# Expert rows read in one piece, tokens read by TensorE with a stride, one semaphore per expert stage, and idle products between the stages

## The chip, the cores and the metric

One NeuronCore of a Trainium2 chip (trn2) runs the kernel. The metric is the device time of one execution in microseconds (us), as the median of several runs. Engines: TensorE (PE in the profile; its weight loads are PEld), VectorE (DVE), ScalarE (ACT), GpSimd (POOL) and SyncE (SP), which issues nearly all transfers to the 16 DMA engines.

## The reference

256 latent tokens and 256 context tokens of 1024 channels pass through two layers, all in float32. Layer 0 mixes tokens with a bidirectional RWKV-7 scan, layer 1 with a gMLP whose spatial gate works on chunks of 128 positions. After each mixer comes a mixture of 16 experts (1024 to 512 to 1024), of which each latent token uses two:

```python
for i in range(DEPTH):                              # DEPTH = 2
    h_lat = ada_norm(x_lat, norm1_g[i], sh1, sc1)
    o_lat = rwkv7_bidir(...) if i == 0 else chunk_sgu(...)
    x_lat = x_lat + gt1 * o_lat
    h_lat = ada_norm(x_lat, norm2_g[i], sh2, sc2)
    x_lat = x_lat + gt2 * moe_ffn(h_lat, w_router, router_bias, ex_w_gate[i], ex_w_up[i], ex_w_down[i])
return rms_norm(x_lat, final_g)

def moe_ffn(h, w_router, router_bias, w_gate, w_up, w_down):
    ...                                             # gates: top 2 of the best of 4 expert groups
    for e in range(N_EXPERTS):                      # 16
        he = jax.nn.silu(t @ w_gate[e]) * (t @ w_up[e])
        out = out + gates[:, e:e + 1] * (he @ w_down[e])
    return out.reshape(shp)
```

## The kernel before

**Layout.** One SBUF tensor, `arena`, is cut by hand. Activations are kept transposed, channels on partitions. Weights stream through a ring of six slots of 16 KB per partition (2 MB each). The order of the work on each engine is written out by hand, as one instruction list for each, and semaphores tie the lists together.

**RWKV part (about 215 to 600 us).** `ITEMS` are eight chunks of 128 tokens: items 0 to 3 are context, 4 to 7 latent (`lat(n)`). For item n+2 VectorE runs `sums` (scans of the log decays, and `KTn = icl * ka + 1 - ka` in eight `tensor_scalar` operations, line 1078) and `tildes`; ScalarE runs `low_rank_out` (sixteen sigmoids for item n+3), `exps` and `n_out`. A triangular system is solved step by step by `eliminate` (lines 331 and 334), the first steps on POOL (`begin`), the rest on VectorE (`blocks_in`). `blocks_out` (line 1117) is a VectorE transpose that feeds POOL; it reads pairs of equal elements and writes single elements 32 columns (128 B) apart. The transposes of `blocks_in` at line 1129 write pairs of neighbours, at line 1131 they work on contiguous data. TensorE multiplies pairs of chunks (`pairs`, `n_pairs`, `values`, `from_state`) and forms the bonus sums, eight products with two columns (line 1814).

**Expert part, `moe(l)` on each engine (about 607 to 906 us and 1157 to 1411 us).** Experts are taken in pairs, 64 places for each. For a pair, TensorE gathers its tokens by a product with a selection matrix (`gather`, line 1942: eight output tiles of two accumulated products; the stationary tile is a piece of `h2tok`), ScalarE copies them to `xs`, TensorE multiplies by the gate and up weights (line 1968, two experts side by side in the array), VectorE forms `he`, TensorE transposes it (line 1977) and multiplies by the down weights (line 1986), VectorE copies the result to `ye`, and `scatter` (line 1951) adds it back, spread over the waits of the next pair. A float32 product is two instructions in the profile, so a gather is 32 loads and 32 matmuls.

The last pairs are for tokens that overflow the 64 places of an expert: up to `MORE` further pairs, as many as the routing asks for. With these inputs layer 0 has one further pair and layer 1 none, so there are 17 pairs.

**Loads.** `stage(j, i)` in `experts(l)` on SP waits until the pair before has used stage j (0 gate, 1 up, 2 down) and then fetches the two experts' weights into the same two ring slots. A partition p gets rows p, 128 + p, ..., each 2 KB (gate, up) or 4 KB (down) long in DRAM. Only the first pair's gate weights have a place of their own, `ahead[0:2]`. For a further pair all six loads count on one semaphore, and each of its stages waits for all six:

```python
expert_pair(l, Q, i + PAIRS, lambda j: pe.wait_ge(more_in[l], i * 96 + 96))
```

Of the kernel before, what the change touches and what calls it, by code (L numbers as in the profile page):

```python
# [6 lines left out]
ACT = mybir.ActivationFunctionType  # L7
# [3 lines left out]
P = 128  # L11
# [25 lines left out]
def build(nc, A, out):  # L37
    ctx = ExitStack()
    with ctx:
# [3 lines left out]
        ARENA = 53200  # L43
# [28 lines left out]
        ones = keep(P)  # L72
        xT = keep(KT, T)
# [5 lines left out]
        epsc = keep(4)  # L79
        tie = keep(16)  # L80
# [104 lines left out]
        ysq = Nr[0].rearrange("p h t -> p (h t)").rearrange("p (t d) -> p t d", d=D)  # L185
# [11 lines left out]
        giveT = mx(PAIRS, T)  # L197
# [5 lines left out]
        ahead = [arena[:, mx.at + UNIT * e:mx.at + UNIT * (e + 1)] for e in range(2)]  # L203
        uT = gm(VG, T)
        vtok = gm(NT, HALF)
        wsT = mx(VG, P)
# [5 lines left out]
        modrow1 = ye.rearrange("p (a b) -> p a b", b=512)  # L212
# [9 lines left out]
        c_in, c_T, dve_made = sem("c_in"), sem("c_transposed"), sem("dve_zeros_and_selector")  # L222
# [9 lines left out]
        g2_in = sem("g2_in")  # L232
# [10 lines left out]
        g_r, f_r = sem("factors32_placed"), sem("factors64_placed")  # L243
# [5 lines left out]
        wo_in, ln_in = sem("wo_in"), sem("lnx_in")  # L249
# [18 lines left out]
        more_in = [sem(f"moe{l}_more_weights") for l in range(2)]  # L268
# [25 lines left out]
        def landings(n):  # L294

            elsewhere = sum(1 for at in U_EX if n >= at + RING and (n - at) % RING < 2)
            return 16 * (FIRST_LOADS[n % RING] + n // RING - 1 - elsewhere)
# [7 lines left out]
        NI = len(ITEMS)  # L305
        LAT0, LAST0 = 4, 6
# [40 lines left out]
        def _(sp):  # L347
# [53 lines left out]
            sp.dma_start(lng, A["rw_lnx_g"][0].partition_broadcast(P)).then_inc(ln_in, 16)  # L401
            sp.dma_start(lnb, A["rw_lnx_b"][0].partition_broadcast(P)).then_inc(ln_in, 16)

            sp.wait_ge(q3_mm, 2 * (LAST0 + 1 - LAT0))
            sp.dma_start(g2, A["rw_g2"][0]).then_inc(g2_in, 16)

            def experts(l):

                src = [A["ex_w_gate"][l].rearrange("(i e) (k p) f -> i e p k f", p=P, e=2),
                       A["ex_w_up"][l].rearrange("(i e) (k p) f -> i e p k f", p=P, e=2),  # L410
                       A["ex_w_down"][l].rearrange("(i e) (k p) f -> i e p k f", p=P, e=2)]
# [6 lines left out]
                def first_gate():  # L418
                    if l == 1:
                        sp.wait_ge(v_ln, 8)  # L420
                        sp.wait_ge(sp_mm, VG)
                        for e in range(2):
                            fetch(0, e, 0, ahead_in, ahead[e])
                        return
                    sp.wait_ge(q3_ev, 2 * (NI - LAT0))
# [1016 lines left out]
        def _(pe):  # L1442
# [677 lines left out]
```

## Time and profile before

| | |
|---|---|
| median of 3 runs | 1434.73 us (1429.76 to 1438.31) |
| profiled execution | 1429.92 us, its span 1428.0 us |
| busy: TensorE / weight loads / VectorE / ScalarE / POOL | 1299.6 / 850.6 / 448.9 / 337.4 / 184.1 us |
| transfers | 320.30 MB, 224 GB/s over the span |
| granted TensorE clock, mean | 0.953 of 2.4 GHz |

The span is the time from the first to the last instruction of the profiled execution. Busy times are sums over it; a matmul's end is modelled, so TensorE shows as busy for most of the time in any case, and what it waits for is read from its timeline and from the chain of waits.

### The profile page before, as it was taken

To read this page: it belongs to the slowest core of one execution; us is meant where nothing else is said; L and a number is where in the kernel's file an instruction comes from. 1 tells how busy PE (TensorE), PEld (TensorE's weight loads), DVE (VectorE), ACT (ScalarE), POOL (GpSimd) and SP (SyncE) were. 2 spreads that over 40 slices of the span, in tenths; PEclk is the share of its full clock that TensorE was granted. 3 is DMA by queue.
4 is the path that set the end of the run, shared out by engine and by line. 5 is a ranking of instruction groups with operands and counts; after the bars stand their busy time and mean duration, and the time that the engine had idled before them with its cause. 6 is when DMAs were issued, how large, how long until landed. Compare 5 with 4: busy or idle time off the path is not lost.

```text
span 1428.0 us, 23887 instructions
## 1 busy us (share of the span) xinstructions
PE 1299.6 (91%) x10402; PEld 850.6 (60%) x10402; DVE 448.9 (31%) x909; ACT 337.4 (24%) x608; POOL 184.1 (13%) x403
## 2 busy tenths in 40 slices
PE   6699999988999999899999995899999989999896
PEld 4355346878889899854444443487448864444444
DVE  2501445659987556430000001200043140000003
ACT  4211144577746321310000000221020121000001
POOL 1000007655565410000000000000000000000000
PEclk9899999999899889899999998999999979999999
DMA  9974011000000403939999996993489609999991
GB/s 331 334 265 150 0 59 61 2 3 3 3 2 3 149 17 119 353 119 376 395 396 394 394 393 259 398 372 123 170 300 396 240 12 339 394 393 393 395 396 71
DMA packets 140873, 320.30 MB, mean 224 GB/s; under 512 B 6961, under 2 KB 8289, under 8 KB 140273
## 3 DMA queue, kind: packets, MB, share of 16 engines
q1 hardware_dynamic: 140288, 318.79, 60.5%
q8 instruction: 71, 1.16, 0.3%
q0 software_dynamic: 64, 0.07, 0.1%
q10 hardware_dynamic: 432, 0.14, 0.0%
q14 instruction: 18, 0.14, 0.0%
HBM read 317.94 MB, written 1.05 MB: 223 GB/s over the span
## 4 chain that ended last, share of the span: by engine, by line
PE 62%; DMA 19%; DVE 6%; POOL 4%; SPq 4%; issue 3%; ACT 2%; ACTq 0%; DVEq 0%; POOLq 0%
DMA arena<-in_ex_w_up 14%; PE psum L1968 12%; PE psum L1446 9%; PE psum L2043 4%; PE psum L1550 4%; PE psum L2080 4%; PE psum L1580 3%; PE psum L1986 3%; SPq L416 3%; POOL arena L334 2%; PE psum L1645 2%; PE psum L1461 2%; POOL arena L331 2%; PE psum L1613 2%; PE psum L1942 2%
## 5 line engine op out<-in xcount | busy, mean ns | idle before, releaser
L1968 PE MATMUL psum<-arena 128*64 128x512 f32 x1088 | 247.8, 612 | 34.4 <-DMA arena<-in_ex_w_up 18.9
L1968 PEld LDWEIGHTS psum<-arena 128*64 128x64 f32 x1088 | 81.1, 140 | 191.9 <-issue 161.7
L1446 PE MATMUL psum<-arena 128*128 128x128 f32 (+2 forms) x560 | 130.3, 393 | 1.5 <-DVE arena L1002 1.5
L1986 PE MATMUL psum<-arena 128*64 128x512 f32 x544 | 120.5, 595 | 4.5 <-ACT arena L841 2.3
L1372 DVE TENSOR_TENSOR arena<-arena,psum 128x512 f32<-128x512 f32 x17 | 11.7, 688 | 335.1 <-PE psum L1968 335.1
L1446 PEld LDWEIGHTS psum<-arena 128*128 128x128 f32 x560 | 86.2, 191 | 42.4 <-issue 36.8
L331 POOL TENSOR_TENSOR arena<-arena 128x58 f32<-128x58 f32 (+16 forms) x181 | 81.8, 452 | 81.3 <-DVE arena L1117 67.8
L334 POOL TENSOR_TENSOR arena<-arena 128x58 f32<-128x58 f32 (+16 forms) x181 | 85.5, 473 | 14.2
L1986 PEld LDWEIGHTS psum<-arena 128*64 128x64 f32 x544 | 41.5, 137 | 74.3 <-issue 74.3
L1942 PEld LDWEIGHTS psum<-arena 128*128 128x128 f32 x544 | 67.5, 206 | 15.1 <-issue 14.4
L1942 PE MATMUL psum<-arena 128*128 (+1 forms) x544 | 70.6, 293 | 3.3 <-DVE arena L1340 2.9
L1951 PE MATMUL psum<-arena 128*128 (+1 forms) x272 | 67.9, 386 | 4.0 <-DVE arena L1374 4.0
L1374 DVE COPY arena<-psum 128x1024 f32<-128x1024 f32 x17 | 20.8, 1225 | 156.8 <-PE psum L1986 156.8
L1550 PE MATMUL psum<-arena 128*128 128x512 f32 x128 | 58.4, 610 | 10.4 <-DVE arena L1002 10.4
L2043 PE MATMUL psum<-arena 128*128 128x256 f32 x256 | 57.9, 391 | 5.1 <-DMA arena<-in_sg_w_in 5.1
L1951 PEld LDWEIGHTS psum<-arena 128*128 128x128 f32 x272 | 48.2, 190 | 22.6 <-issue 11.4
L837 ACT COPY arena<-psum 128x1024 f32<-128x1024 f32 x17 | 17.2, 1012 | 180.4 <-PE psum L1942 180.4
L1580 PE MATMUL psum<-arena 128*128 128x512 f32 x128 | 57.9, 601 | 0.0
L2043 PEld LDWEIGHTS psum<-arena 128*128 128x128 f32 x256 | 50.3, 197 | 12.6 <-issue 5.4
L2080 PE MATMUL psum<-arena 128*128 128x256 f32 x256 | 55.4, 379 | 0.0
L2080 PEld LDWEIGHTS psum<-arena 128*128 128x128 f32 x256 | 48.6, 190 | 6.5
L1136 DVE TENSOR_TENSOR arena<-psum,arena 128x1024 f32<-128x1024 f32 x32 | 38.0, 1217 | 45.6 <-PE psum L1613 45.4
(296 smaller groups left out, 1654.3 us busy)
## 6 DMA issues: line engine op xcount, KB each, us to landing
arena<-in_ex_w_gate SPq DMA_DIRECT2D x34, 2048.0 KB, 17.9
arena<-in_ex_w_up SPq DMA_DIRECT2D x34, 2048.0 KB, 19.2
arena<-in_ex_w_down SPq DMA_DIRECT2D x34, 2048.0 KB, 19.1
arena<-in_w_mod SPq DMA_DIRECT2D x24, 2048.0 KB, 12.0
arena<-in_sg_w_in SPq DMA_DIRECT2D x8, 2048.0 KB, 19.7
arena<-in_sg_w_out SPq DMA_DIRECT2D x4, 2048.0 KB, 21.3
arena<-in_rw_wk SPq DMA_DIRECT2D x2, 2048.0 KB, 20.3
arena<-in_rw_wv SPq DMA_DIRECT2D x2, 2048.0 KB, 8.8
```

The costliest lines, as they stand in the source:

```text
L331: eng.tensor_tensor(t, bc(Lc[:, j, j + 1:NB], 1, [P, k, r]), Z[:, 0:k, j:j + 1].broadcast_to([P, k, r]), ALU.mult).then_inc(el, 1)
L334: eng.tensor_tensor(Z[:, 0:k, j + 1:NB], Z[:, 0:k, j + 1:NB], t, ALU.add).then_inc(el, 1)
L416: sp.dma_start(s.rearrange("p (k f) -> p k f", f=src[j].shape[-1]), src[j][i, e]).then_inc(done, 16)
L1446: mm = pe.matmul(dest, lhs(i), rhs(i), start=(i == 0), stop=(i == k - 1))
L1550: mm = pe.matmul(bank(m % 5), w[:, k, P * (m % 4):P * (m % 4) + P], xj[0][:, k, :], start=(k == 0), stop=(k == KT - 1))
L1580: mm = pe.matmul(bank(b), xj[1][:, k, P * t:P * t + P], w[:, k, :], start=(k == 0), stop=(k == KT - 1))
L1942: mm = pe.matmul(psum[:, 2048 + P * k:2048 + P * k + P], h2tok[:, t, P * k:P * k + P], pick[:, t, 0:P] if i is None else pick[:, t, bass.d ...
L1951: mm = pe.matmul(bank(m // 2)[:, T * (m % 2):T * (m % 2) + T], ye[:, P * m:P * m + P], giveT[:, i, :], start=(opening and m % 2 == 0), sto ...
L1968: mm = pe.matmul(bank(4 + j)[SLOTS * e:SLOTS * e + SLOTS, :], xs[:, k, SLOTS * e:SLOTS * e + SLOTS], w[2 * j + e][:, FFN * k:FFN * k + FFN ...
L1986: mm = pe.matmul(bank(6 + hf)[SLOTS * e:SLOTS * e + SLOTS, :], heT[:, k, SLOTS * e:SLOTS * e + SLOTS], w[4 + e][:, D * k + 512 * hf:D * k ...
L2043: mm = pe.matmul(bank(m // 2)[:, T * (m % 2):T * (m % 2) + T], w[:, k, P * (m % 4):P * (m % 4) + P], h2T[:, k, :], start=(k == 0), stop=(k ...
L2080: mm = pe.matmul(bank(m // 2)[:, T * (m % 2):T * (m % 2) + T], w[:, k, P * m:P * m + P], uT[:, 4 * u + k, :], start=(u == 0 and k == 0 and ...
```

## The change

Five things change.

1. Expert weights are read as "(p k)" and not "(k p)": partition p gets rows 8p to 8p + 7 (gate, up) or 4p to 4p + 3 (down), which lie together in DRAM, 16 KB. So that the products still match, the stationary tiles of the gather take every eighth column of `h2tok`, and the transposes of `he` every fourth column. `h2tok` and `he` themselves are stored as before.
2. The first pair's first up load also has a place of its own (`ahead[2]`), so the second pair's can be fetched early.
3. The further pairs' loads count on one semaphore for each stage (gate, up, down).
4. `idle_products`, products of the identity with constants whose result nobody reads, stand on TensorE before and after waits between the stages.
5. In the RWKV part: five of the eight `tensor_scalar` operations of `sums` are done by ScalarE from item 2 on (`key_factors`, `BY_ACT = 5`); a sigmoid on one column (`sigmoid_set`) is put ahead so that the table is loaded earlier; the first half of `low_rank_out` is moved ahead of the state's copy in the context items; the bonus sums move into `from_state` or `low_rank`, to bank 4, and VectorE adds them before `tildes`; for items 6 and 7 one `pairs` moves ahead of the wait for the turned block; the last products of a latent item wait for each half of U by itself.

Some semaphores are merged and some places in `arena` are moved. The core of the diff:

```diff
-                src = [A["ex_w_gate"][l].rearrange("(i e) (k p) f -> i e p k f", p=P, e=2),
...
+                src = [A["ex_w_gate"][l].rearrange("(i e) (p k) f -> i e p k f", p=P, e=2),
...
-                        mm = pe.matmul(psum[:, 2048 + P * k:2048 + P * k + P], h2tok[:, t, P * k:P * k + P],
+                        mm = pe.matmul(psum[:, 2048 + P * k:2048 + P * k + P], h2tok[:, t, :].rearrange("q (p k) -> q k p", k=KT)[:, k, :],
...
-                    mm = pe.transpose(bank(6)[:, P * k:P * k + P], he[:, P * k:P * k + P], ident)
+                    mm = pe.transpose(bank(6)[:, P * k:P * k + P], he.rearrange("s (p k) -> s k p", k=FT)[:, k, :], ident)
...
-                    w[0:2] = ahead
+                    w[0:3] = ahead
...
-                        expert_pair(l, Q, i + PAIRS, lambda j: pe.wait_ge(more_in[l], i * 96 + 96))
+                        expert_pair(l, Q, i + PAIRS, lambda j: pe.wait_ge(more_in[j], (i + earlier) * 32 + 32))
...
+            def idle_products(b, count):
+
+                for i in range(count):
+                    pe.matmul(bank(b)[:, 0:2 * P], ident, steady, start=True, stop=True)
...
             half_tok(1)
+            idle_products(2, 6)
             half_logits(0).then_inc(lg_mm, 1)
             half_tok(0)
+            idle_products(2, 6)
...
                 mm.then_inc(rank_mm, 1)
+                idle_products(2, 3)
 
             def router(l, q):
                 pe.wait_ge(small_in, 32)
+                idle_products(2, 8)
...
+            def key_factors(n):
+
+                act.wait_ge(z_sig, 16 * n + 16)
+                for m in range(KT - BY_ACT, KT):
+                    act.activation(KTl[n % 2][:, m, :], icl[:, m, :], ACT.Identity, bias=omka[:, m:m + 1],
+                                   scale=ka_cols[:, m:m + 1]).then_inc(ka_r, 1)
+
+            def sigmoid_set(col):
+                act.activation(idle_col[:, col:col + 1], epsc[:, 0:1], ACT.Sigmoid)
...
+                if not lat(n):
+                    low_rank_out(n + 3, 0, 4)
                 if n < LAST0:
                     act.wait_ge(s_mm, n + 1)
                     act.copy(W[:, 0:512], psum[:, 0:512]).then_inc(s_out, 1)
-                if n + 3 < NI:
+                if not lat(n):
+                    low_rank_out(n + 3, 1, 6)
+                elif n + 3 < NI:
...
-                for m in range(KT):
+                for m in range(KT if n < 2 else KT - BY_ACT):
...
-            def from_state(at, left, d):
+            def from_state(at, left, d, bonus_of=None):
 
                 for h in range(HEADS):
+                    if bonus_of is not None and h % 2 == 0:
+                        bonus_mm = bonus_sum(bonus_of, 4, h // 2)
...
+                else:
+                    pe.wait_ge(q1_ev, 2 * n + 1)
+                    pairs(KTn, RTn, 0, 0, q2_mm)
...
-                    pe.wait_ge(u_ev, 2 * n + 2)
                     for h in range(HEADS):
+                        if h % 8 == 0:
+                            pe.wait_ge(u_ev, 2 * n + h // 8 + 1)
```

## Rows read from the trace of the kernel before

**Rows 1.** The page's strips over the span, 40 slices of 35.7 us.
```profile
DMA  9974011000000403939999996993489609999991
GB/s 331 334 265 150 0 59 61 2 3 3 3 2 3 149 17 119 353 119 376 395 396 394 394 393 259 398 372 123 170 300 396 240 12 339 394 393 393 395 396 71
```

**Rows 2.** The chain of waits, second expert stage: start us, us, what.
```profile
1266.94 4.87 SPq L416
...
1271.90 19.79 DMA arena<-in_ex_w_up
```

**Rows 3.** TensorE's timeline in both expert stages: start us, us, line, shape, count [idle before].
```profile
644.67 13.95 PE L1968 MATMUL psum<-arena 128*64 128x512 f32 x64
...
673.48 13.95 PE L1968 MATMUL psum<-arena 128*64 128x512 f32 x64
...
690.16 7.09 PE L1986 MATMUL psum<-arena 128*64 128x512 f32 x32
...
838.16 8.78 PE L1968 MATMUL psum<-arena 128*64 128x512 f32 x32 [2.54 <-DMA arena<-in_ex_w_up]
...
849.67 7.09 PE L1986 MATMUL psum<-arena 128*64 128x512 f32 x32
...
862.90 3.84 PE L1942 MATMUL psum<-arena 128*128 128x128 f32 x32 [0.46 <-ACT arena L855]
880.04 15.58 PE L1968 MATMUL psum<-arena 128*64 128x512 f32 x64 [13.30 <-DMA arena<-in_ex_w_down]
...
1194.42 13.95 PE L1968 MATMUL psum<-arena 128*64 128x512 f32 x64
...
1399.02 7.09 PE L1986 MATMUL psum<-arena 128*64 128x512 f32 x32
```

**Rows 4.** Stretches: busy times of the engines, then TensorE clock, DMA share, GB/s.
```profile
700.00:708.00 8.00, 8.00 (x44) 3.87 (x44) 0.00 (x0) 1.01 (x1) 0.00 (x0) 1.00 1.05 388
712.00:719.00 7.00, 7.00 (x34) 3.27 (x31) 0.69 (x1) 0.00 (x0) 0.00 (x0) 1.00 1.03 407
...
911.00:920.00 9.00, 9.00 (x83) 4.08 (x72) 2.31 (x6) 2.40 (x5) 0.00 (x0) 1.00 1.03 421
```

**Rows 5.** Timelines of SP and TensorE between the first experts and the gMLP.
```profile
888.80 9.68 SPq L349 DMA_DIRECT2D arena<-in_w_mod  x4
...
929.77 4.60 PE L2043 MATMUL psum<-arena 128*128 128x256 f32 x10 [5.05 <-DMA arena<-in_sg_w_in]
```

**Rows 6.** TensorE's timeline, the bonus sums of one item.
```profile
428.14 1.95 PE L1814 MATMUL psum<-arena 128*128 128x2 f32 x16
```

**Rows 7.** VectorE's groups by form: busy us, mean ns; then one contiguous operation.
```profile
L1117 DVE STREAM_TRANSPOSE arena<-arena 128x1024 f32<-128x1024 f32 x8 | 15.5, 1935 | 25.6 <-ACT arena L721 25.6
...
L1129 DVE STREAM_TRANSPOSE arena<-arena 128x512 f32<-128x512 f32 x8 | 5.7, 712 | 0.2
...
426.46 1.22 DVE L1109 TENSOR_TENSOR arena<-arena 128x1024 f32<-128x1024 f32 x1
```

**Rows 8.** A stretch ahead of the first experts, and TensorE's timeline there and later.
```profile
600.00:616.00 16.00, 10.47 (x49) 9.52 (x50) 13.06 (x52) 2.69 (x4) 0.00 (x0) 0.57 0.34 126
...
607.80 6.62 PE L1942 MATMUL psum<-arena 128*128 128x128 f32 x32 [1.43 <-DVE arena L1340]
...
1143.25 6.98 PE L1914 MATMUL psum<-arena 128*128 128x16 f32 x32 [3.50 <-ACT arena L639]
...
1157.74 6.44 PE L1942 MATMUL psum<-arena 128*128 128x128 f32 x32 [1.43 <-DVE arena L1340]
```

**Rows 9.** Timelines of ScalarE, VectorE and TensorE in the RWKV part.
```profile
289.42 1.28 ACT L705 ACT_TABLE_LOAD   x1
...
296.79 1.95 DVE L1117 STREAM_TRANSPOSE arena<-arena 128x1024 f32<-128x1024 f32 x1 [10.70 <-ACT arena L721]
...
337.00 3.83 DVE L1078 TENSOR_SCALAR arena<-arena 128x128 f32<-128x128 f32 x8
...
353.52 0.29 DVE L331 TENSOR_TENSOR arena<-arena 128x130 f32<-128x130 f32 x1 [1.20 <-POOL arena L334]
...
523.89 0.18 PE L1752 MATMUL psum<-arena 32*32 32x32 f32 x1 [0.78 <-ACT arena L764]
```

More of the change, by code:

```diff
@@ L79, in build @@
         epsc = keep(4)
+        idle_col = keep(4)
         tie = keep(16)
@@ L202, in build @@
         ye = mx(D)
-        ahead = [arena[:, mx.at + UNIT * e:mx.at + UNIT * (e + 1)] for e in range(2)]
+        ahead = [arena[:, mx.at + UNIT * e:mx.at + UNIT * (e + 1)] for e in range(3)]
         uT = gm(VG, T)
         vtok = gm(NT, HALF)
+        mx.at = max(mx.at, gm.at)
         wsT = mx(VG, P)
@@ L267, in build @@
         ahead_in = sem("second_gate_weights")
-        more_in = [sem(f"moe{l}_more_weights") for l in range(2)]
+        more_in = [sem(f"moe_more_{w}") for w in ("gate", "up", "down")]
         gm_in = sem("gmlp_rows_in")
@@ L294, in landings @@
         def landings(n):
-            elsewhere = sum(1 for at in U_EX if n >= at + RING and (n - at) % RING < 2)
+            elsewhere = sum(1 for at in U_EX if n >= at + RING and (n - at) % RING < 3)
             return 16 * (FIRST_LOADS[n % RING] + n // RING - 1 - elsewhere)
@@ L305, in build @@
         NI = len(ITEMS)
+        BY_ACT = 5
         LAT0, LAST0 = 4, 6
@@ L421, in first_gate @@
                         sp.wait_ge(sp_mm, VG)
[L422 to L425, printed above, removed]
-                    for e, (done, n) in enumerate(((u_mm, 2 * NI), (y_mm, NI - LAT0))):
-                        sp.wait_ge(done, n)
+                        sp.wait_ge(sp_ev, VG // 2)
+                    else:
+                        sp.wait_ge(q3_ev, 2 * (NI - LAT0))
+                        sp.wait_ge(u_mm, 2 * NI)
+                    for e in range(2):
                         fetch(0, e, 0, ahead_in, ahead[e])
+                    if l == 0:
+                        sp.wait_ge(y_mm, NI - LAT0)
+                    fetch(1, 0, 0, ahead_in, ahead[2])
                 if l == 0:
@@ L447, in stage @@
                     sp.wait_ge(used[j], i)
-                    for e in range(2):
+                    for e in (1,) if j == 1 and i is SECOND else range(2):
                         fetch(j, e, i, loaded[(U_EX[l] + 2 * j + e) % RING])
@@ L1596, in rows_of, with bonus_sum, low_rank @@
                 return slice(64 * (h % 2), 64 * (h % 2) + 64)
-            def low_rank(n, g, b):
+            def bonus_sum(n, b, m):
+                return pe.matmul(bank(b)[:, 2 * m:2 * m + 2], sig[:, m, :], rksel[:, m, :], start=True, stop=True)
+            def low_rank(n, g, b, bonus_of=None):
                 d, c = ITEMS[n]
                 for m in range(4 * g, 4 * g + 4):
+                    if bonus_of is not None:
+                        for j in range(2 * (m % 4), 2 * (m % 4) + 2):
+                            bonus_mm = bonus_sum(bonus_of, 4, j)
                     for i, src, rows, to in ((1, loa, slice(64 * d, 64 * d + 64), b),
@@ L1809, in _ @@
                     mm.then_inc(u_mm, 1)
-                def bonus_sums():
-                    pe.wait_ge(prod_r, n + 2 - LAT0 + 1)
-                    for m in range(8):
-                        mm = pe.matmul(bank(1)[:, 2 * m:2 * m + 2], sig[:, m, :], rksel[:, m, :], start=True, stop=True)
-                    mm.then_inc(bon_mm, 1)
                 def next_state():
@@ L1995, in wait @@
                         if i is FIRST and j == 0:
[L1996 removed]
+                            pe.wait_ge(ahead_in, 48 * (l + 1))
                             return
[L1998 removed]
+                        for e in (1,) if i is FIRST and j == 1 else range(2):
                             n = U_EX[l] + 2 * j + e
[L2000 removed]
+                            pe.wait_ge(loaded[n % RING], i * 16 + landings(n) - (16 if 2 * j + e < 3 else 0))
                     return wait
```

105 lines of the change are left out of this document (63 added, 42 removed).

## The prediction

> **What bounds the kernel now.** I began with the strips of the page. During both expert stages (660 to 880 us and 1180 to 1400 us) the 16 DMA engines are busy without a break at about 394 GB/s [rows 1]. The chain of waits says what that means there: TensorE is released again and again by the landing of an up load that was issued some 20 us before [rows 2]. TensorE's own timeline gives the price. Early in the stage, before the transfers have fallen behind, a pair of experts takes 673.48 − 644.67 = 28.81 us [rows 3]. A pair's six loads of 2,097,152 B are 12.58 MB, which at 394 GB/s need 31.9 us. So every pair falls 3.1 us further behind, and from the fourth pair on TensorE waits, 2.5 us where it is shown, after which the clock also runs low (8.78 us for 32 matmuls that otherwise take 7.09) [rows 3].
>
> The stage is thus bound by transfers, but only by a tenth: if they become faster, TensorE is the next bound at 28.8 us a pair, and whatever the change adds to TensorE inside a pair is then paid in full, 17 times (8 pairs in each layer, one further pair in the first).
>
> **The change, part by part.**
>
> *Longer rows.* Gate and up rows are now 2 KB in DRAM and down rows 4 KB; with "(p k)" each partition reads 16 KB in one piece. Three stretches show the rate against the row: 388 GB/s with 2 KB rows, 407 with 4 KB (down), 421 while mostly 8 KB rows of the gMLP vectors were read [rows 4]. Per engine that is 84.5 ns, 161.0 ns and 311.3 ns for a row: some 75 ns for every 2 KB and 9 ns for the row itself. I estimate 612 ns for 16 KB, 428 GB/s, 29.4 us a pair. The backlog then grows by 0.6 us a pair, less than 5 us over a layer, and the extra load kept in `ahead[2]` gives 4.9 us of head start: the transfers no longer stop TensorE. Lower bound of the gain: rows beyond 4 KB bring nothing (407 GB/s, 30.9 us a pair), which would return at most some 5 us a layer.
>
> What the stage gains without DMA waits: in the first layer the last regular pair ends at 849.67 + 7.09 = 856.8; at 28.81 us a pair it would end at 644.67 + 6 × 28.81 + (697.25 − 673.48) = 841.3, which is 15.5 us less. In the second layer 1406.1 becomes 1194.42 + 172.9 + 23.8 = 1391.1, 15.0 us less [rows 3].
>
> *One semaphore per stage for the further pair.* Its gate matmuls now wait for all six loads. Its tokens are gathered at 862.90 + 3.84 and copied 1 us later, at 867.8, but the gate starts at 880.04, and cold: 8.8 us to its end at 888.8 instead of 7.0 [rows 3, 5]. With a count for the gate alone it starts at 867.8: 12.2 + 1.7 = 13.9 us. The modulation and gMLP loads are issued at that gate's end (888.80), and the gMLP's first matmul waits for the last of them 41 us later [rows 5]; that distance stays, so the first layer's gain up to the gMLP is 15.5 + 13.9 = 29.4 us.
>
> *Reading with a stride.* This is the doubtful part. The gather takes its stationary tile from `h2tok` at every eighth column (32 B apart), the four transposes of `he` at every fourth (16 B apart). In the gather 32 loads with their matmuls take 3.84 us, 0.12 us each [rows 3]; 16 matmuls of only 2 columns behind a full 128-column load take 1.95 us, also 0.12 us each [rows 6]. So the weight load sets the pace of the gather and a slower load is not hidden. No weight load of this trace is strided. The nearest rows are VectorE's. The 512-element transposes, whose side that is not contiguous goes in pairs, take 0.71 us; 1024 contiguous elements take 1.22 us, so 0.20 us are fixed and an element costs 1.00 ns. The transpose L1117 writes single elements 128 B apart and takes 1.935 us for 1024, 1.70 ns each [rows 7]. If a TensorE column also costs 1.70 ns once each lies apart, a load takes 0.218 us. That adds 0.098 us to 32 loads of the gather and to 4 of the transposes: 3.5 us a pair, 60.0 us in all, since each pair is then 32.3 us on TensorE and the faster transfers cover nothing of it. Bounds: below, nothing (no row shows TensorE pay for a step); above, 3.4 ns a column, if L1117 pays for its source, where two elements share a place, and not for its writes: 0.435 us a load, 193 us in all. I take 1.70 ns, since the paired writes at the same distance cost nothing extra, which puts the price on the single ones. The Trainium skill's page "SBUF — State Buffer" (section "Door 1: The DMA port swizzle") speaks against the change too: SBUF is read in lines of 16 bytes, an access needs a second hit in its line to run at full rate, and crossing to a new line at each access costs. L1117 against the paired transposes agrees; for TensorE no row here shows it.
>
> *Idle products and the clock.* Before the gathers TensorE pauses for VectorE's routing, and the mean granted clock of 600 to 616 us is 0.57 [rows 8], so part of it is at 1.2 GHz. The first gather takes 6.62 us there and 6.44 us in the second layer instead of 3.84, the second layer's logits 6.98 us, at full clock half of that [rows 8]. The products sit in the pauses before them; 3 to 8 of them, 2 instructions each at 0.12 us, are 0.7 to 1.9 us and fit. I count 2.8 + 2.6 + 3.5 = 8.9 us. Bounds: 0, if they don't keep the clock, and 11 with the small matmuls between. The others cost and bring nothing: they fill waits.
>
> *RWKV part.* ScalarE's table load (1.28 us) is taken ahead, and half of the sigmoids go ahead of the state's copy, in time in which ScalarE waits for TensorE. Behind them stands `n_out`, for which VectorE waits 10.70 us in the first item [rows 9]: about 2.4 us less. In the next three items POOL's elimination ends last; VectorE comes 1.20 us early [rows 9], so the 5 of 8 `tensor_scalar` operations (0.48 us each) that go to ScalarE free VectorE for nothing. If the elimination no longer covered it, VectorE's move would be worth 2.4 us an item. VectorE now waits for the bonus sums ahead of the tildes and not behind them, in the same cover. In the last four items TensorE ends last. Bonus sums (1.95 us [rows 6]) only change their place in its queue. Pairs moved ahead of the wait for the turned block, and the output started on half of U, fill three gaps of 0.78 us like the one shown [rows 9]: 2.3 us. Together 4.7 us; bounds 0 and 9.
>
> **The sum.** 29.4 + 15.0 + 8.9 + 4.7 = 58.0 us gained, 60.0 us lost to the stride: span 1428.0 + 2.0 = 1430.0 us. The profiled execution took 1429.92 us, 1.9 more than its span, and the median of three runs (1434.73) is 1.0034 times that. So (1430.0 + 1.9) × 1.0034 = 1437 us. A measurement of this kernel can tell about 0.5% (7 us) from no change. With the pairs' 0.12 us load at 0.24 the time is 1450, with VectorE's factor of 1.7 on 0.12 us it is 1428; own range of this case 1424 to 1450.
>
> **Rivals.**
>
> *The stride is free.* For it: it is another engine with another port, and nothing in this trace shows that its 0.9 ns a column is the most that the port can do. Against: the VectorE rows. Then 1428.0 − 58.0 = 1370.0 us of span, 1377 us.
>
> *The stride is free and longer rows bring nothing*, because HBM or something else holds 388 GB/s. Against: three rates rising with the row. What stays is 13.9 for the further pair, 5.4 us of head start in each layer, 8.9 and 4.7: 1428.0 − 38.3, reported as 1396 us.
>
> *A partial price*, 0.14 to 0.18 us a load: 12 to 37 us lost, 1389 to 1414 us.
>
> *Slower: a column costs its place each time.* At 3.4 ns a column TensorE needs 40 us a pair: 1428.0 − 58.0 + 193 = 1563, reported as 1570 us. The change loses more than 0.5% from 3.8 us a pair on, a load of 0.227 us, which is just above what I take; so part of my own case ends here as well. It wins more than 0.5% below 0.203 us.
>
> **Chances.** Price near 1.7 ns: 0.50 (within it 0.10 faster, 0.23 the same, 0.17 slower by over 0.5%). Free: 0.30. Free without faster transfers: 0.08. Partial: 0.07. 3.4 ns: 0.05. Together 0.55 faster, 0.23 the same, 0.22 slower. The range goes from just under the free case to just over my own, 1368 to 1452.
>
> **What the changed profile would show.** The gather's 32 matmuls: near 7.0 us if I am right, 3.84 if the stride is free. Expert loads at 420 GB/s or more when TensorE lets them run, DMA engines idle for part of each pair, and no wait of TensorE for an up load. The further pair's gate right behind its gather's copy. The first gather and the logits at full clock. VectorE's wait for `n_out` about 8 us in the first item. I am wrong if the gather's loads keep their 0.12 us, or if a new wait stands behind the gather or the bonus sums.

## The result: 1474 us, 2.99% slower

The changed kernel took 1474.17 us (median of four executions, 1468.18 to 1486.89) against 1432.24 us for the kernel before on the same chip: a ratio of 1.0299 with a 95% interval of 1.0216 to 1.0381. The forecast was 1437 us with a range of 1368 to 1452 us, so it missed, by 37 us. The ratios and their intervals, here and below, are an estimate that sets slow executions aside, and need not equal the quotient of two medians, which take in all of them. The profiled execution took 1470.01 us, its span 1468.1 us, 40.1 us more than before.

The strips of the page after the change, 40 slices of 36.7 us, answer to [rows 1]; the strip of the granted clock of the kernel before comes first:

```profile
PEclk9899999999899889899999998999999979999999
```

```profile
PEclk9999999997899779999999999999989999999999
DMA  9973011000000304817999897993499517999980
GB/s 331 329 277 115 0 58 59 2 3 2 2 2 3 145 16 169 346 60 304 389 390 387 360 371 318 395 387 106 169 349 425 200 43 292 388 389 387 386 346 29
```

Two things stand there. In the expert stages the DMA engines are no longer full throughout, so something else sets the pace. And in the mixer slices 10 and 11 (330 to 404 us) and 14 and 15 (477 to 550 us) show a granted clock of 7 and 8 tenths; the mixer of the kernel before has no slice below 8.

TensorE's timeline after the change, to be read against [rows 3, 5, 8] (start us, us, line, shape, count, idle before):

```profile
628.43 7.86 PE L1998 MATMUL psum<-arena 128*128 128x128 f32 x32
...
672.13 13.95 PE L2024 MATMUL psum<-arena 128*64 128x512 f32 x64
...
687.42 0.63 PE L2033 MATMUL psum<-arena 128*128 128x128 f32 x4
...
695.86 7.88 PE L1998 MATMUL psum<-arena 128*128 x32
...
705.02 13.95 PE L2024 MATMUL psum<-arena 128*64 128x512 f32 x64
...
908.46 13.95 PE L2024 MATMUL psum<-arena 128*64 128x512 f32 x64 [1.18 <-ACT arena L860]
...
956.47 3.91 PE L2102 MATMUL psum<-arena 128*128 128x256 f32 x17 [0.56 <-issue]
...
1182.89 7.86 PE L1998 MATMUL psum<-arena 128*128 128x128 f32 x32
...
1439.12 7.09 PE L2042 MATMUL psum<-arena 128*64 128x512 f32 x32
```

The reader is to see three things. A pair takes 705.02 − 672.13 = 32.89 us instead of 28.81 in [rows 3], and 4.04 of the 4.08 us more (7.88 against 3.84) are those of the gather, L1998. No wait of TensorE for a transfer is left in the expert stages (3.2 us remain in the gMLP part, for the modulation weights): the 13.30 us ahead of the further pair's gate have become 1.18 us, the 5.05 us ahead of the gMLP 0.56 us. The first gathers of both layers run at full clock (7.86 us for strided loads, the same as any other).

From these starts the loss can be placed. The first gather starts at 628.43 and not 607.80: 20.6 us are lost before it, in the mixer. From there to the gMLP it is 6.1 us more, in the gMLP and the second routing 1.5 us less, and from the second layer's first gather to its last down product 14.9 us more. Together 40.1 us.

### The profile page after: what moved, and what is told of

It is laid out like the page before. It is cut to its first block, busy times and chain, and to the rows that moved or that the text cites. A ratio compares the mean times of both kernels' runs of the same rounds, so it can differ in the third digit from the quotient of the medians.

```text
span 1468.1 us, 24081 instructions
## 1 busy us (share of the span) xinstructions
PE 1401.8 (95%) x10496; PEld 953.6 (65%) x10496; DVE 433.1 (30%) x879; ACT 348.2 (24%) x642; POOL 182.2 (12%) x403
## 3 DMA queue, kind: packets, MB, share of 16 engines
q8 instruction: 72, 1.18, 0.3%
## 4 chain that ended last, share of the span: by engine, by line
PE 87%; DVE 5%; ACT 2%; issue 2%; DMA 2%; POOL 1%; ACTq 0%; DVEq 0%; POOLq 0%
PE psum L2024 16%; PE psum L1998 9%; PE psum L1475 9%; PE psum L2042 8%; PE psum L2007 4%; PE psum L1586 4%; PE psum L2102 4%; PE psum L2139 4%; PE psum L1616 3%; PE psum L1689 3%; PE psum L1495 3%; PE psum L1657 2%; PE psum L1867 2%; PE psum L1698 2%; DMA arena<-in_w_mod 1%
## 5 line engine op out<-in xcount | busy, mean ns | idle before, releaser
L2024 PE MATMUL psum<-arena 128*64 128x512 f32 x1088 | 238.7, 597 | 3.4 <-ACT arena L860 3.4
L2024 PEld LDWEIGHTS psum<-arena 128*64 128x64 f32 x1088 | 78.6, 138 | 154.3 <-issue 151.1
L1998 PEld LDWEIGHTS psum<-arena 128*128 128x128 f32 x544 | 130.8, 334 | 12.9 <-issue 12.2
L1998 PE MATMUL psum<-arena 128*128 (+1 forms) x544 | 134.0, 405 | 0.5 <-ACT arena L878 0.5
L2042 PE MATMUL psum<-arena 128*64 128x512 f32 x544 | 120.5, 595 | 2.3 <-ACT arena L864 2.3
L1475 PEld LDWEIGHTS psum<-arena 128*128 128x128 f32 x560 | 86.2, 191 | 42.4 <-issue 36.8
L2042 PEld LDWEIGHTS psum<-arena 128*64 128x64 f32 x544 | 38.9, 137 | 74.2 <-issue 74.2
L2007 PE MATMUL psum<-arena 128*128 (+1 forms) x272 | 67.9, 386 | 4.0 <-DVE arena L1403 4.0
L2007 PEld LDWEIGHTS psum<-arena 128*128 128x128 f32 x272 | 48.5, 191 | 22.7 <-issue 11.4
L2102 PEld LDWEIGHTS psum<-arena 128*128 128x128 f32 x256 | 48.6, 190 | 7.5 <-issue 0.9
L2139 PEld LDWEIGHTS psum<-arena 128*128 128x128 f32 x256 | 48.6, 190 | 6.6
```

The costliest lines, as they stand in the source:

```text
L1475: mm = pe.matmul(dest, lhs(i), rhs(i), start=(i == 0), stop=(i == k - 1))
L1998: mm = pe.matmul(psum[:, 2048 + P * k:2048 + P * k + P], h2tok[:, t, :].rearrange("q (p k) -> q k p", k=KT)[:, k, :], pick[:, t, 0:P] if i ...
L2007: mm = pe.matmul(bank(m // 2)[:, T * (m % 2):T * (m % 2) + T], ye[:, P * m:P * m + P], giveT[:, i, :], start=(opening and m % 2 == 0), sto ...
L2024: mm = pe.matmul(bank(4 + j)[SLOTS * e:SLOTS * e + SLOTS, :], xs[:, k, SLOTS * e:SLOTS * e + SLOTS], w[2 * j + e][:, FFN * k:FFN * k + FFN ...
L2042: mm = pe.matmul(bank(6 + hf)[SLOTS * e:SLOTS * e + SLOTS, :], heT[:, k, SLOTS * e:SLOTS * e + SLOTS], w[4 + e][:, D * k + 512 * hf:D * k ...
L2102: mm = pe.matmul(bank(m // 2)[:, T * (m % 2):T * (m % 2) + T], w[:, k, P * (m % 4):P * (m % 4) + P], h2T[:, k, :], start=(k == 0), stop=(k ...
```

## The experiments

Ratios are against runs of the kernel before on the same chip, with 95% intervals; 0.001 is 1.4 us. "mixer" is the RWKV part, whose eight items each take some 33 us.

**gather_contiguous.** Only the layout of `h2tok` and the gather's reading:

```diff
-act.copy(h2tok[:, t, to:to + 512], bank(4 + b))
+dst = h2tok[:, t, :].rearrange("q (k p) -> q p k", p=P)[:, 64*(b%2):64*(b%2)+64, :]
+act.copy(dst, bank(4 + b).rearrange("q (p k) -> q p k", k=KT))
...
-h2tok[:, t, :].rearrange("q (p k) -> q k p", k=KT)[:, k, :]
+h2tok[:, t, P * k:P * k + P]
```

> The changed kernel, but ScalarE writes the tokens permuted (channel p*8+k at column k*128+p), so that the gather's weight loads read adjacent columns again. Strided loads cost all of it (theory A): a gather of 32 products goes back from 7.88 us to about 3.84 us, 17 gathers give 69 us, time about 1405 us. Rival B, the transfers of 29 us a pair take the place: a pair falls only from 32.85 us to about 30 us, and the time to about 1425 us. Rival C, the loads were not the bound: no change, 1474 us. The ScalarE copies that write with a stride may take a little longer than before; four of each layer lie ahead of the first gather, at most 2 us in all.

1407.8 us, 0.9811 (0.9738 to 0.9883): 0.0488 below the changed kernel, 70 us by the ratios and 66 by the medians. Theory A holds; the rival in which the transfers take the place falls.

**mixer_before.** All edits inside the mixer's items undone.

> The changed kernel with every edit inside the items of the mixer undone (bonus sums, key factors on ScalarE, order of the sigmoids, moved products, waits by halves); the MoE part, the idle products and the transfers stay changed. If the 21 us of the mixer come from those edits, whichever: the output projection starts at about 557 us and the time is about 1452 us. If they come from outside (idle products ahead, transfers, chance of the clock): it starts at about 575 us and the time stays over 1465 us.

1448.7 us, 1.0105 (1.0060 to 1.0151): 0.0194, 28 us back; by the medians 25.5. In its trace the first gather starts at 607.15 us, not at 628.43:

```profile
607.15 7.83 PE L1958 MATMUL psum<-arena 128*128 128x128 f32 x32
```

So the mixer's own edits lose it, and nothing outside.

**contiguous_mixer_before**, and the same kernel again as **contiguous_again**: both costs away.

> Both costs taken away: the gather reads adjacent columns as in gather_contiguous and the mixer's items are those of the kernel before. If the two costs are independent and add (theory A: 66 us and 25 us): 1474 - 66 - 25 = 1383 us. If the transfers now set the pace: not under 1400 us.

> The run contiguous_mixer_before a second time with more rounds, since three runs are compared with it (one_semaphore 0.9734, rows_2kb 0.9814, no_idle_products 0.9683) and its own four executions lie from 1372.4 to 1387.4 us: a ratio between 0.957 and 0.967 if those four were typical, and then 0.7% or more of the first two differences stands. Half a clock for some 30 us in the last two items of some executions is expected again, and with it a spread of 15 us.

1380.9 us, 0.9622 (0.9550 to 0.9695), and 1379.1 us, 0.9635 (0.9605 to 0.9664). Added up from the single runs (66 and 25.5 us by the medians) the time would be 1382 us, so the two costs are independent and add, and this version is 3.7% faster than the kernel before. The second run is the base for those that follow. Its TensorE timeline shows pairs of 28.84 us, and its stretches (busy times, clock, DMA share, GB/s) transfers at 427 GB/s without a wait:

```profile
1180.00:1320.00 140.00, 140.00 (x724) 67.64 (x722) 9.56 (x10) 10.97 (x15) 0.00 (x0) 1.00 1.01 427
```

**bonus_back.** The bonus sums as before (PE: one block behind the next state, bank 1; VectorE's addition late), the mixer's other edits kept.

> The changed kernel, but with the bonus sums where the kernel before has them (one block of 8 pairs behind the next state, bank 1, VectorE's addition late), and the rest of the mixer as changed. Theory A, that the moved and interleaved bonus sums cost the mixer its 21 us by bringing TensorE's granted clock down to half in each item: the start of the output projection goes from 579 us back to about 558 us, time about 1453 us. Rival B, that it is the order of sigmoids, VectorE's work given to ScalarE or the other moved waits: less than 5 us come back, time about 1470 us.

1467.6 us, 1.0262 (1.0187 to 1.0336). That is 7 us back by the medians, with intervals that overlap, where Theory A said 21: as put there it falls. In its profiled execution, its fastest (1455.2 us), the stretch at half clock that the changed kernel has at 343 us (18 us) is gone, the one at 384 us (14 us) is two of 7 us, and the one of 38 us in the seventh item stays.

**bonus_block.**

```diff
-for m in range(4 * g, 4 * g + 4):
-    for j in range(2 * (m % 4), 2 * (m % 4) + 2): bonus_mm = bonus_sum(bonus_of, 4, j)
+for j in range(8): bonus_mm = bonus_sum(bonus_of, 4, j)
+for m in range(4 * g, 4 * g + 4):
```

> The changed kernel with the bonus sums at their new place, but as one block of 16 small products ahead of the low-rank products (or the state products) instead of interleaved with them. If interleaving is what brings the clock down: most of the 21 us come back, time about 1455 us. If it is the early place, where TensorE waits or works thinly whatever the order: no change beyond 5 us, about 1470 us.

1461.2 us, 1.0179 (1.0101 to 1.0257): 17 us less by the ratio, 13 by the medians, but the intervals overlap; unclear.

**bonus_only.** mixer_before with the bonus edit alone. That edit is more than the place of the sums: TensorE's waits for their input (`prod_r`, a product of VectorE) and for VectorE's addition (`bon_ev`) move forward with them, the two halves of `low_rank` change places, and ScalarE's sigmoids of items 5 and 6 wait for both halves.

> The run mixer_before with one edit of the mixer put back as changed: the bonus sums ahead of u, interleaved, and VectorE's early addition. The first four runs leave two costs in the mixer, of about 11 us each: one up to the sixth item, which went away with the bonus sums moved back, and one in the last two items, which did not. Theory A, bonus sums bear the first alone: the sixth item's inverse starts about 8 us later than in mixer_before and the time is about 1458 us. Theory B, they bear both: about 1470 us. Theory C, nothing by themselves: 1449 us.

1484.2 us, 1.0348 (1.0278 to 1.0418): 35 us slower than mixer_before. By the ratios it even stands 7 us above the changed kernel with all the edits, though with intervals that overlap. None of the three theories said so much. Its TensorE timeline shows a wait that the changed kernel hardly has:

```profile
340.91 0.99 PE L1614 MATMUL psum<-arena 128*128 128x2 f32 x4 [2.70 <-DVE arena L1089]
...
385.47 0.98 PE L1614 MATMUL psum<-arena 128*128 128x2 f32 x4 [2.18 <-DVE arena L1089]
```

The moved sums wait 2.70 and 2.18 us for VectorE's product (0.21 us at the first of these places in the changed kernel, where ScalarE has taken five of VectorE's eight key factors), and TensorE's clock is then at half for 21 us each time. So the two edits are not independent: the one on ScalarE makes the input of the moved sums ready earlier. That these waits are why the bonus edit alone costs as much as all the edits together, or more, is argued from the trace, not shown by a run.

**key_only.** mixer_before with five of eight key factors on ScalarE.

> The run mixer_before with five of each item's eight key factors given to ScalarE, as in the changed kernel. The prediction put nothing on it, since the next step of VectorE there waits for GpSimd. If that holds: 1449 us, within 5 us. If it frees VectorE: up to 2.4 us for each of 6 items, 1435 us. If ScalarE's later copies of U and the state wait for it: some 3 us per item slower, 1465 us.

1468.4 us, 1.0260 (1.0185 to 1.0334): 22 us slower than mixer_before by the ratio and 20 by the medians, through an edit on which the prediction put nothing. ScalarE's timeline in mixer_before, and then in key_only, shows where it goes (start us, us, operation):

```profile
278.10 1.01 ACT L783 COPY arena<-psum 128x1024 f32<-128x1024 f32 x1
279.14 1.01 ACT L785 COPY arena<-psum 64x1024 f32<-64x1024 f32 x1
```

```profile
278.33 2.03 ACT L717 ACTIVATE arena<-arena 128x128 f32<-128x128 f32 x5
280.27 0.99 ACT L796 COPY arena<-psum 128x1024 f32<-128x1024 f32 x1
281.29 1.01 ACT L798 COPY arena<-psum 64x1024 f32<-64x1024 f32 x1
```

The five activations stand ahead of two copies out of PSUM, which come 2.2 us later. TensorE waits for the second one, 1.29 us, and its product after that wait runs at half clock in the main (3.48 us for 32 matmuls against 2.08 in mixer_before). One stretch of key_only (PE busy first; the clock is the third number from the end):

```profile
282.34 1.88 PE L1810 MATMUL psum<-arena 64*64 64x64 f32 x17 [1.29 <-ACT arena L798]
```

```profile
279.00:291.00 12.00, 10.71 (x97) 10.23 (x96) 7.58 (x9) 8.59 (x11) 4.67 (x10) 0.72 0.00 1
```

The same 12 us in mixer_before have a clock of 1.00 and 167 matmuls instead of 97.

**key_filled.** Whether the half clock is the cost, or only follows it, is asked by giving TensorE more to do:

```diff
 mm.then_inc(w_mm, 1)
+if not lat(n):
+    idle_products(6, 6)
 pe.wait_ge(m3_ev, n + 1)
```

> The run key_only (1468.4 us) with 6 idle products of 256 columns on TensorE in items 0 to 3, ahead of the product that in key_only waits 1.29 us for ScalarE (the copy of T1b, behind the key factors). About 1.3 us of work at full clock, put where TensorE stood still. Theory A, that the wait of about 1.3 us brings half a clock for 7 to 17 us and that this, not the wait itself, is the cost: the half clock at 283, 317, 358 and 395 us goes away and the time falls towards mixer_before, about 1455 us. Rival B, the wait or VectorE's chain sets the pace and the clock only follows: 1468 us or up to 5 us more.

1457.3 us, 1.0164 (1.0109 to 1.0220), by the medians 11 us under key_only; the intervals just overlap. The trace is plainer. The same stretch of key_filled, and its clock from 215 to 440 us, where key_only has 0.86:

```profile
279.00:291.00 12.00, 11.84 (x124) 10.95 (x123) 7.59 (x9) 8.58 (x11) 4.16 (x9) 1.00 0.00 1
215.00:440.00 225.00, 206.50 (x3619) 184.10 (x3608) 148.15 (x314) 141.30 (x255) 133.15 (x280) 0.96 0.04 12
```

The fifth item's first merge (L1767, the first products behind the inversion of its blocks) starts at 403.1 us instead of 413.2. With work added and ScalarE's queue as late as before, four items are 10 us shorter: the clock behind the short waits costs more than the waits. This holds for the four items that were filled. From 440 to 600 us, where nothing was filled, the same execution has a clock of 0.84 and key_only one of 0.93, so that the whole of it took 1466.7 us, the slowest of its five, against 1463.0.

**key_late.** The key factors behind ScalarE's copies of W and F, on top of contiguous_mixer_before. The diff is against their place in key_only.

```diff
-if n + 2 < NI: key_factors(n + 2)
 act.copy(Ktok, psum[:, 2048:3072]).then_inc(bk_tok, 1)
...
 act.copy(F[0:64, :, 64:128], by_slot(2, 64)[0:64, :, :]).then_inc(m4_ev, 1)
+if n < LAST0: key_factors(n + 2)
```

> The run contiguous_mixer_before (1380.9 us) with the five key factors on ScalarE, but behind its copies of W and F, where it stands idle for 2.15 us, instead of ahead of its copies of Ktok and T1b. Theory A, their place ahead of copies that TensorE waits for is the cost: same as contiguous_mixer_before, 1378 to 1384 us. Rival B, ScalarE has no room at all: about 1400 us, the 20 us by which key_only stands over mixer_before.

1396.7 us, 0.9760 (0.9699 to 0.9820), 18 us above the base. Its four executions scatter from 1377.2 to 1404.1 us, those of the base from 1374.0 to 1383.2. Theory A is not borne out: another place in the queue does not make the edit reliably free. Its one profiled execution is its fastest and doesn't show what the slower ones lose. Their mean granted clock does: 0.957 to 0.964 against 0.966 to 0.977 in contiguous_again, while their span times clock, 1341 to 1342 us, is that of contiguous_again (1339 to 1342 in four of five).

**bonus_pairs_back.** bonus_back with the moved `pairs(KTn, RTn, 0, 0, q2_mm)` of the seventh item put back.

> The run bonus_back with the product pairs(KTn, RTn, 0, 0, q2_mm) of the seventh item also put back where the kernel before has it, behind the first merge. If that moved product is what makes the gap and the half clock of the last items (half clock from 491 to 523 us in bonus_back, none there in mixer_before): the output projection starts at about 557 us instead of 567 us, time about 1452 us. If not: about 1462 us, as bonus_back.

1464.6 us, 1.0146 (1.0063 to 1.0228), from executions between 1448.9 and 1481.7 us; the interval overlaps that of bonus_back. Inconclusive.

**filled_item6.** The base with 12 idle products in the seventh item.

```diff
 mm.then_inc(m1_mm, 1)
+if n == LAST0:
+    idle_products(3, 12)
```

> The run contiguous_mixer_before with 12 more idle products of 256 columns (2.75 us at full clock) in the seventh item, behind its first merge, where TensorE stands still for 2.4 us at 482 us, ahead of 31 us at half clock (494 to 525 us). Theory A, that the short wait brings the long half clock: it goes in this execution and the median falls by up to 12 us, to about 1369 us. Rival B, that it is chance or has another cause: 1381 to 1384 us.

1377.5 us, 0.9610 (0.9570 to 0.9650), no different from contiguous_again. The stretch meant, first in contiguous_mixer_before and then in filled_item6:

```profile
494.00:525.00 31.00, 31.00 (x212) 30.19 (x210) 2.73 (x4) 3.02 (x3) 9.10 (x22) 0.51 0.02 5
```

```profile
494.00:525.00 31.00, 30.23 (x338) 29.39 (x330) 9.24 (x21) 9.62 (x14) 9.18 (x23) 0.88 0.06 19
```

Theory A's 1369 us did not come. TensorE is busy for all of the 31 us in the first and does 212 matmuls at half clock; in the second it does 338. But contiguous_again, without any filler, has no such stretch in these items either (it has one of 24 us at 302 us instead). That it comes and goes between executions is part of why these kernels scatter over 15 us; the filler isn't shown to prevent it. Nor is it tied to the edits of the mixer: the profiled executions of step2, step4 and step16 below, with the mixer of the kernel before, have 41, 38 and 49 us at half clock from the same place on.

**one_semaphore, rows_2kb, no_idle_products.** Each takes one gain of the changed kernel away from the base.

```diff
-.then_inc(more_in[j], 16)
+.then_inc(more_in[l], 16)
...
-pe.wait_ge(more_in[j], (i + earlier) * 32 + 32)
+pe.wait_ge(more_in[l], i * 96 + 96)
```

> The run contiguous_mixer_before (1380.9 us, ratio 0.9622) with the further pair of layer 0 waiting on one semaphore for all six of its transfers again, as the kernel before does, instead of one for each stage. The prediction puts 13.9 us on this edit, from the 13.30 us wait ahead of that pair. With the whole rows the transfers are faster, so somewhat less may be left: theory A, 8 to 14 us slower, about 1392 us. Rival B: another wait has taken its place, within 3 us of 1381.

> The run contiguous_mixer_before with the expert weights fetched in the rows of the kernel before again (channel k*128+p, 2 KB and 4 KB pieces), gather and transposes plain, the rest as changed (third unit ahead, a semaphore for each stage, idle products). TensorE takes 28.8 us a pair, and the transfers of the kernel before 32.2 us for 12.6 MB at 390 GB/s. Theory A, the wide rows end the waits for transfers: without them 15.5 us come back in layer 0 and up to 15 in layer 1, time about 1410 us. Rival B, the third unit ahead alone is enough: 1385 us.

> The run contiguous_mixer_before without any idle product (all eight places outside the mixer's items). The prediction puts 8.9 us on them, by the granted clock of 0.57 ahead of the first gather and the slow gathers of 6.62 and 6.44 us that followed. Theory A: the first gather of each layer takes 6.4 to 7 us again instead of 3.84, time 1390 us. Rival B: the clock is granted without them as well, 1381 us.

one_semaphore: 1390.2 us, 0.9734 (0.9681 to 0.9786), 14 us above the base by the ratios, 11 by the medians. Its TensorE timeline has the old wait again; the base's line comes second:

```profile
857.97 15.45 PE L1985 MATMUL psum<-arena 128*64 128x512 f32 x64 [10.54 <-DMA arena<-in_ex_w_down]
```

```profile
852.69 13.95 PE L1985 MATMUL psum<-arena 128*64 128x512 f32 x64 [1.18 <-ACT arena L842]
```

The wait is 9.4 us longer and the matmuls behind it 1.5 us, 10.9 us together.

rows_2kb, in which the transposes of `he` and ScalarE's copies are plain as well: 1406.4 us, 0.9814 (0.9760 to 0.9869), 26 us above it. TensorE's waits for up loads from 600 us on (us in total, times, longest), first in the kernel before, then in rows_2kb, are the same:

```profile
PE psum L1968 <- DMA arena<-in_ex_w_up: 18.9, 10, 2.5
```

```profile
PE psum L1984 <- DMA arena<-in_ex_w_up: 18.3, 10, 2.5
```

no_idle_products: 1388.0 us, 0.9683 (0.9644 to 0.9723), 7 us above it by the ratios and 9 by the medians, with intervals that just overlap. In its TensorE timeline the first gathers are slow as in [rows 8]:

```profile
610.63 6.26 PE L1958 MATMUL psum<-arena 128*128 128x128 f32 x32 [1.43 <-DVE arena L1345]
...
1119.21 5.40 PE L1929 MATMUL psum<-arena 128*128 128x16 f32 x32 [3.51 <-ACT arena L643]
...
1132.11 6.63 PE L1958 MATMUL psum<-arena 128*128 128x128 f32 x32 [1.43 <-DVE arena L1345]
```

The second layer's logits take 5.40 us here, 3.75 in the changed kernel and 4.89 in contiguous_again, where the clock falls to half within them in spite of the idle products.

**step2, step4, step16.** mixer_before with the tokens stored so that the gather reads the same channels at another step. The diff is that of step2 and step4 (S is 2 or 4); step16 also puts the two halves of the tokens side by side, to get a step of 16.

```diff
+dst = h2tok[:, t, :].rearrange("q (g p r) -> q p g r", p=P, r=S)[:, 64*(b%2):64*(b%2)+64]
+act.copy(dst, bank(4 + b).rearrange("q (p g r) -> q p g r", g=8//S, r=S))
...
+h2tok[:, t, :].rearrange("q (g p r) -> q g r p", p=P, r=S)[:, k // S, k % S, :]
```

> As step4, with a step of 2 columns (8 bytes). Steps of 4, 8 and 16 columns all gave gathers of 7.3 to 7.9 us against 3.9 us for adjacent columns. Theory A, any step at all takes the load off its fast path: 7.3 to 7.9 us a gather, 1449 us. Rival B, it goes by lines of 16 bytes, of which two elements share one here: about 5.9 us (half the extra), 1415 us.

> The run mixer_before (1448.7 us, gather with a step of 8 columns, 32 bytes) with ScalarE's copies writing the tokens so that the gather reads the same channels with a step of 4 columns (16 bytes). The step of 1 gave 1381 us. Theory A, the price rises with the step up to 8 and 16 bytes are nearly free, as the four transposes of he with that step suggest (0.63 us against 0.60): a gather takes 3.9 to 4.2 us, time 1383 to 1388 us. Rival B, any step at all costs: about 7.9 us a gather, 1449 us. Rival C, in proportion: 5.5 us, 1409 us.

> As step4, with a step of 16 columns (64 bytes). If the price is that of lines of 32 bytes or less, all reached at step 8: a gather stays at 7.9 us, time 1449 us. If it goes on growing with the step: up to 16 us a gather, 1585 us.

1389.2 us, 0.9703 (0.9665 to 0.9740); 1454.9 us, 1.0119 (1.0040 to 1.0199); 1445.1 us, 1.0079 (1.0039 to 1.0118). One gather of 32 loads in each, from TensorE's timelines of contiguous_again (step 1), step2, step4, mixer_before (step 8) and step16:

```profile
783.78 3.84 PE L1959 MATMUL psum<-arena 128*128 x32
```

```profile
797.79 4.04 PE L1959 MATMUL psum<-arena 128*128 x32
```

```profile
781.60 7.73 PE L1959 MATMUL psum<-arena 128*128 x32
```

```profile
804.59 7.88 PE L1958 MATMUL psum<-arena 128*128 x32
```

```profile
782.87 7.27 PE L1959 MATMUL psum<-arena 128*128 x32
```

So a step of 8 bytes costs the gather 5%, and from 16 bytes on it takes twice as long, with no growth behind that. (By its gathers step2 would lose 17 × 0.20 = 3.4 us to the base and it stands 10 us above it; its profiled execution has 41 us at half clock in the seventh item, and what is left of the difference isn't shown to be the step's.) Both the expectation "16 bytes nearly free" and "any step costs all" fall, and so does a price in proportion. The Trainium skill's page "SBUF — State Buffer" (section "Door 1: The DMA port swizzle") says that an access needs a second hit in its line of 16 bytes: at step 2 two columns share a line, at step 4 each has its own. These runs agree (4.04 against 7.73 us), but for the 5% that step 2 still costs.

## Why the prediction was wrong

Two terms of the sum failed, the mixer by its mechanism and the stride by its size; most of the rest held.

*The mixer (−4.7 us forecast, bounds 0 and 9 us of gain; +20.6 us before the first gather).* This is the step that failed, and it alone took the time out of the stated range: with the mixer's edits undone and the stride left in, the kernel takes 1448.7 us. Of it, two sentences: that the bonus sums "only change their place in its queue", and that the five operations given to ScalarE "free VectorE for nothing". Both looked at one engine and priced the other at zero. The runs put 22 us on the second alone and 35 us on the first alone, and some 28 us on all the edits together, so they don't add. The prediction named its own sign of this, "a new wait stands behind the gather or the bonus sums", and that wait is there (L1168 below).

That the edits lose it is shown by the runs; by what path is shown only for the key factors, in part, by key_filled. For the bonus sums the changed kernel's own trace has to serve. TensorE's timeline there (start us, us, line, shape, count):

```profile
342.59 0.58 PE L1635 MATMUL psum<-arena 128*128 128x2 f32 x4 [0.21 <-DVE arena L1110]
343.52 1.01 PE L1635 MATMUL psum<-arena 128*128 128x2 f32 x4
344.47 0.80 PE L1646 MATMUL psum<-arena 64*128 64x128 f32 x4
...
350.25 7.09 PE L1867 MATMUL psum<-arena 128*128 128x64 f32 x32
357.27 3.58 PE L1878 MATMUL psum<-arena 128*64 128x64 f32 x64
```

and its stretches (PE busy first, then the others, clock, DMA share, GB/s):

```profile
338.00:343.00 5.00, 4.79 (x72) 4.54 (x71) 4.38 (x4) 4.92 (x5) 4.61 (x6) 1.00 0.00 0
343.00:361.00 18.00, 18.00 (x168) 16.96 (x172) 12.12 (x34) 6.92 (x16) 7.53 (x14) 0.53 0.00 1
...
497.00:535.00 38.00, 36.81 (x346) 35.41 (x348) 2.85 (x3) 7.73 (x11) 16.42 (x42) 0.51 0.10 37
```

At 343 us, among the interleaved two-column bonus sums, the clock falls to half and stays there for 18 us, in which the profile shows no idle time of TensorE: the u products (L1867) take 7.09 us instead of 3.79. In the kernel before the fall comes later, at 354 us, in a pause of 2.44 us, and lasts 7 us. Counted microsecond by microsecond from 215 to 600 us TensorE is below 0.8 of its clock for 49 us before, 39 in mixer_before, 86 in key_only, 101 after, 110 in bonus_only. The extra 52 us at half clock are 26 us of work. But 38 of the 101 us are the stretch at 497 us, and stretches like it also stand in executions without any edit of the mixer (31 us in contiguous_mixer_before, 38 to 49 us in step2, step4 and step16), so this one isn't shown to be the edits' doing. The 25 to 28 us between the medians and ratios of the two kernels don't rest on it.

Span times mean clock says the same of whole executions: 1440.8 × 0.977 = 1408 for mixer_before, 1468.1 × 0.955 = 1402 for the changed kernel, 1461.0 × 0.960 = 1403 for key_only, 1482.6 × 0.952 = 1411 for bonus_only. In full-clock time they are within 1% of each other: the edits left that time as it was and lowered the clock. Within one kernel it holds more closely still: over the ten executions of mixer_before the span runs from 1436 to 1459 us, and its product with the clock only from 1403 to 1408.

Behind the bonus sums VectorE stands in turn. Its waits from 215 to 600 us (us in total, times, longest), for the bonus sums in the kernel before, and then in the changed kernel:

```profile
DVE arena L1188 <- PE psum L1814: 3.6, 4, 1.3
```

```profile
DVE arena L1161 <- PE psum L1657: 57.3, 11, 29.1
DVE arena L1168 <- PE psum L1635: 28.0, 4, 10.0
```

L1168 is the addition at its new, early place, where it waits 28.0 us and not 3.6, and the tildes stand behind it; "in the same cover" was wrong, as it holds VectorE for 5.5 us at 342 us and so delays the next item.

What stays open: whether the clock or VectorE's delay is the greater part of what the bonus edit costs, what lowers the clock in key_late, and what decides in which execution half a clock lasts 7 us and in which 31. A placement of the bonus sums that costs nothing other than the old one wasn't found.

*The size of the stride (60.0 us forecast, 17 × 4.04 = 68.7 us in the trace, 66 and 68 us by the medians of the two pairs of runs, 70 and 69 by their ratios).* The mechanism was right: the load sets the gather's pace and nothing hides it. Mis-sized was the column, 1.70 ns from VectorE's transpose; the load takes 7.88 / 32 = 0.246 us, 1.92 ns a column. That VectorE's figure came within 13% was luck in part: it belongs to writes of single elements 128 B apart, and the steps here were reads at 32 B, with a price that turned out to be a factor of two from 16 B on. The term for the transposes of `he` was wrong: 0.63 us for four against the 0.99 us forecast. They have the same step of 16 bytes at which the gather doubles, and why they escape isn't known; their weight loads do get longer, from 141 to 203 ns on average, but the products don't show it.

*What held.* Waits for transfers gone: 30.5 us forecast for the rows and the third unit ahead, and the rows alone are worth 26 us. A rate of 428 GB/s estimated, 427 measured. The semaphore for each stage: 13.9 us forecast, 11 to 14 measured, 10.9 in the trace. Idle products: 8.9 us forecast, 7 to 9 measured, which is hardly clear of the noise. Inside the mixer's 4.7 us, the 2.4 us from sigmoids taken ahead did not come: the first transposes behind `n_out` start at 296.59 us against 296.79 in [rows 9]; the 2.3 us for the moved pairs were not measured by themselves.

Measured against forecast span the miss is 1468.1 − 1430.0 = 38.1 us: 25.3 in the mixer (20.6 + 4.7), 8.7 in the size of the stride, and 4.1 in small terms of the two expert stages and the gMLP.

## What to carry to other kernels

When an operand is read in another order, pay for the permutation once where it is written, here by ScalarE's copies out of PSUM, and leave TensorE's weight loads contiguous, or two columns to 16 bytes at most (5% here). When work is moved between engines, price the queue it joins, and what waits there, before the one it leaves. And where TensorE's clock already falls in pauses, look at each edit by what it makes of the clock afterwards: in key_only waits of about 1.3 us cost more through the clock than by themselves, and useless work put into them gave 10 us back in the trace.

## What the runs showed of the hardware

A weight load of 128 float32 columns in the gather takes 0.120 us with adjacent columns, 0.126 us with a step of 8 bytes, and about twice as long at 16, 32 and 64 bytes (0.242, 0.246, 0.227 us). The clock, once at half, can stay there for 31 us while TensorE is busy without a break (contiguous_mixer_before, 494 to 525 us), and another execution of the same kernel (contiguous_again) has no such stretch there.
